# Order of the first loads in a hybrid decoder block: x tiles, forget slab and value slab behind named tiles

### Which function is being tuned?

```python
h = rmsnorm(x, norm_mix_g)                       # x: (4, 4096, 1024) float32
q, f, i, g, c_gate, b_gate, xb, gate_a, gate_b = split(h @ w_in)   # 4x512, 3x512, 2x1024
f = lb + (1 - lb) * sigmoid(f)                   # forget gate
o = recurrence(S_t = diag(f_t) S_{t-1} + (1 - f_t) v_t^T, o_t = S_t^T silu(q_t) / sqrt(128), v = i)
y_a = (rmsnorm(o) * silu(g)) @ w_branch_a
y_b = (b_gate * causal_conv3(c_gate * xb)) @ w_branch_b
x = x + (sigmoid(gate_a) * y_a + sigmoid(gate_b) * y_b) @ w_out
h2 = rmsnorm(x)
x = x + (silu(h2 @ w_ffn_gate) * (h2 @ w_ffn_up)) @ w_ffn_down     # 2816 wide
out = rmsnorm(x)
```

### Which lines change?

Loading. The first x tile is issued ahead of the constants; the fifth and sixth tile wait for the second and third. The third and fourth quarter of the forget slab wait for the first and second tile (before: both for the second). The value slab is cut in quarters that wait for the tiles 2, 3, 3 and 4, counted from 0 (before: one load that waits for tile 3). The three convolution slabs wait for the tiles 6, 8 and 10 (before: 7, 9 and 11).

Computing. The operand `hpre` is tracked by its four tiles, not as a whole. The forget projections of block 0 are made by 128 columns (four tiles times four heads times eight matmuls), those of block 1 by 256 columns, all ahead of the gates. The DMA rate that the scheduler assumes goes from 300 to 340 bytes per ns.

```diff
-DMA_RATE = 300.0e3
+DMA_RATE = 340.0e3
...
-            b_hpre.append(reg(f"hpre{i}b", "arena", O_OG + i * 8192, 8192))
+            b_hpre.append(reg_group([f"hpre{i}t{t}" for t in range(4)], "arena", O_OG + i * 8192, 8192))
...
-        P.dma("sp", lambda E: E.dma_start(out=cst[:], in_=cst_d), writes=[b_cst], chan=b_cst, nbytes=20000)
...
-                P.dma("sp", lambda E: E.dma_start(out=xt1[k], in_=src[row:row + 128, :]), writes=[b_xt1[k], xm[n]], chan=b_xt1[k])
+                P.dma("sp", lambda E: E.dma_start(out=xt1[k], in_=src[row:row + 128, :]), reads=[xm[n - 3]] if n in (4, 5) else [],
+                      writes=[b_xt1[k], xm[n]], chan=b_xt1[k])
...
-        for _ in range(NX):
+        load_more()
+        P.dma("sp", lambda E: E.dma_start(out=cst[:], in_=cst_d), writes=[b_cst], chan=b_cst, nbytes=20000)
+        for _ in range(NX - 1):
             load_more()
...
-        load_next([None, None, xm[1], xm[1]], 4)
-        load_next([xm[3]])
+        load_next([None, None, xm[0], xm[1]], 4)
+        load_next([xm[2], xm[3], xm[3], xm[4]], 4)
...
+        def mm_part(bk, sl, b_sl, m, rhs, b_rhs, c0, nc_):
+            def fn(E):
+                last = None
+                for c in range(8):
+                    o_ = (m * 8 + c) * 128
+                    last = E.matmul(pb(bk)[:, c0:c0 + nc_], lhsT=sl[:, o_:o_ + 128], rhs=rhs[:, c, c0:c0 + nc_],
+                                    start=(c == 0), stop=(c == 7), skip_group_check=True)
+                return last
+            P.op("pe", fn, reads=list(b_sl) + list(b_rhs), writes=[bk.buf], dur=8 * MMC * nc_ / T + 0.1)
...
         def pf_gen(i):
             sf, b_sf = slab("f")
-            hT, b_h = hpre[i % 2], [b_hpre[i % 2]]
+            hT, b_h = hpre[i % 2], b_hpre[i % 2]
+            fb = [F2_(), F2_()]
+            if i < 2:
+                g = 128 if i == 0 else 256
+                for c0 in range(0, T, g):
+                    for h in range(4):
+                        mm_part(fb[h // 2][h % 2], sf, [b_sf[h]], h, hT, b_h[c0 // 128:(c0 + g) // 128], c0, g)
             for pr in range(2):
                 A, b_A = Apool[(2 * i + pr) % 4]
-                gate_head(pr, sf, b_sf, hT, b_h, F2_(), A, b_A)
+                gate_head(pr, sf, b_sf, hT, b_h, fb[pr], A, b_A, i < 2)
...
-        load_next([xm[7]])
-        load_next([xm[9]])
-        load_next([xm[11]])
+        load_next([xm[6]])
         merge((seq(pf_gen(0), pv_gen(0)), 13.8), (norm_gen(hpre[1], hm(1)), 2.5))
+        load_next([xm[8]])
+        load_next([xm[10]])
```

More of the change, by code:

```diff
@@ L448, in reg, with reg_group @@
             return b
+        def reg_group(ns, space, off, size):
+            keep = len(spans)
+            out = []
+            for n in ns:
+                b = Buf(n)
+                for (s2, o2, z2, b2) in spans[:keep]:
+                    if s2 == space and off < o2 + z2 and o2 < off + size:
+                        b.al.append(b2)
+                        b2.al.append(b)
+                out.append(b)
+            for b in out:
+                spans.append((space, off, size, b))
+            return out
         def area(name, off, size, dt=BF16):
@@ L591, in build_nc, with need @@
         ch_sw = [[Buf(f"rsw{i}_{j}") for j in range(4)] for i in range(R)]
+        def need(b):
+            assert b.w is not None
+            return [b]
         def load_next(gates=(), ncut=1):
@@ L610, in load_next @@
                 P.dma("pool", lambda E, s=s, idx=idx, a=a, z=z: E.dma_start(out=ring[s][:, a:z], in_=w_d[idx][:, a:z]),
-                      reads=[gates[q]] if q < len(gates) and gates[q] is not None else [], writes=wb, chan=ch_sw[s][q],
+                      reads=need(gates[q]) if q < len(gates) and gates[q] is not None else [], writes=wb, chan=ch_sw[s][q],
                       nbytes=(z - a) * 512)
@@ L760, in norm_gen, with gate_head @@
             yield 0.5
-        def gate_head(pr, sl, b_sl, rhs, b_rhs, bk, A, b_A):
-            for q in range(2):
-                mm_fm(bk[q], sl, [b_sl[2 * pr + q]], 2 * pr + q, 8, 0, rhs, b_rhs)
+        def mm_part(bk, sl, b_sl, m, rhs, b_rhs, c0, nc_):
[7 more added lines that the diff above has]
+            P.op("pe", fn, reads=list(b_sl) + list(b_rhs), writes=[bk.buf], dur=8 * MMC * nc_ / T + 0.1)
+        def gate_head(pr, sl, b_sl, rhs, b_rhs, bk, A, b_A, done=False):
+            if not done:
+                for q in range(2):
+                    mm_fm(bk[q], sl, [b_sl[2 * pr + q]], 2 * pr + q, 8, 0, rhs, b_rhs)
             actf(A, bank2(bk[0]), AF.Exp, [bk[0].buf, bk[1].buf], b_A, scale=-1.0)
@@ L797, in vtile @@
             bk = F_()
-            mm_tok(bk, lambda c: hT[:, c, t * 128:(t + 1) * 128], [si[:, c * 512:(c + 1) * 512] for c in range(8)], b_si + b_h)
+            mm_tok(bk, lambda c: hT[:, c, t * 128:(t + 1) * 128], [si[:, c * 512:(c + 1) * 512] for c in range(8)], b_si + [b_h[t]])
             if eng == "act":
@@ L1242, in build_nc @@
         b_out = bufs("out", 16)
-        hm = lambda i: (lambda t: [b_hpre[i]])
+        hm = lambda i: (lambda t: [b_hpre[i][t]])
         mn = lambda b: (lambda t: [b_hT[b][t]])
@@ L1251, in build_nc @@
         drain(norm_gen(hpre[0], hm(0)))
-        P.op("dve", lambda E: E.tensor_copy(out=hcol[:, :, 0:1], in_=hpre[0][:, :, 1:2]), reads=[b_hpre[0]], writes=[b_hcol])
-        P.op("dve", lambda E: E.tensor_copy(out=hcol[:, :, 1:2], in_=hpre[0][:, :, 0:1]), reads=[b_hpre[0]], writes=[b_hcol])
-        load_next([xm[7]])
-        load_next([xm[9]])
-        load_next([xm[11]])
+        P.op("dve", lambda E: E.tensor_copy(out=hcol[:, :, 0:1], in_=hpre[0][:, :, 1:2]), reads=[b_hpre[0][0]], writes=[b_hcol])
+        P.op("dve", lambda E: E.tensor_copy(out=hcol[:, :, 1:2], in_=hpre[0][:, :, 0:1]), reads=[b_hpre[0][0]], writes=[b_hcol])
+        load_next([xm[6]])
         merge((seq(pf_gen(0), pv_gen(0)), 13.8), (norm_gen(hpre[1], hm(1)), 2.5))
+        load_next([xm[8]])
+        load_next([xm[10]])
         late_consts()
```

### What does the profiler show before the change?

The page is one execution under the profiler, slowest core; times in us unless marked ns, Lnnn a source line. Parts: engine busy times, 40 slices in busy tenths (PEclk is TensorE's granted clock), DMA queues, the critical chain, the costliest instruction groups (busy, mean ns, idle before and its releaser), DMA issues.

```text
span 1053.0 us, 14620 instructions; the slowest of 8 cores (1046.6 to 1053.0 us)
## 1 busy us (share of the span) xinstructions
PE 1003.1 (95%) x5163; PEld 481.7 (46%) x5264; DVE 464.0 (44%) x645; ACT 410.0 (39%) x698; POOL 21.5 (2%) x46
## 2 busy tenths in 40 slices
PE   1689999999999999999999999999999999999997
PEld 0354554454544545444444444444444444444443
DVE  4674686554757666435656332212212112232222
ACT  3574884366767584324343221111111111111111
POOL 1000000000000000000000000000000000000000
PEclk9999999999999999999999999999999999999999
DMA  9953235107000063464346654020221307332211
GB/s 187 235 162 117 58 85 88 32 1 121 1 1 1 1 97 64 87 114 120 100 131 137 168 106 77 4 41 1 41 40 25 57 7 194 106 115 100 80 60 60
DMA packets 19654, 84.84 MB, mean 81 GB/s; under 512 B 2304, under 2 KB 2304, under 8 KB 16256
## 3 DMA queue, kind: packets, MB, share of 16 engines
q0 software_dynamic: 5472, 33.03, 19.5%
q1 hardware_dynamic: 14112, 50.88, 15.2%
HBM read 100.16 MB, written 16.78 MB: 111 GB/s over the span
## 4 chain that ended last, share of the span: by engine, by line
PE 90%; DMA 4%; ACT 2%; issue 1%; DVE 1%; SPq 0%; ACTq 0%; DVEq 0%
PE pf L709 60%; PE pf L718 24%; DMA ring<-x_prev 2%; DMA arena<-x_main 2%; PE pf L736 2%; ACT arena L687 1%; PE pf L1104 1%; PE pf L925 1%; PE pf L1037 0%; PE pf L791 0%; PE pf L1078 0%; PE pf L865 0%; PE pf L1056 0%; PE pf L1076 0%; ACT stat L687 0%
## 5 line engine op out<-in xcount | busy, mean ns | idle before, releaser
L709 PE MATMUL pf<-hT,ring 128*128 128x512 bf16 x2627 | 597.4, 381 | 5.8 <-ACT stat L687 2.8
L709 PEld LDWEIGHTS pf<-hT,ring 128*128 128x128 bf16 x2688 | 262.4, 98 | 315.9 <-issue 10.4
L718 PE MATMUL pf<-ring,arena 128*128 128x512 bf16 x1064 | 240.6, 380 | 1.3
L718 PEld LDWEIGHTS pf<-ring,arena 128*128 128x128 bf16 x1088 | 106.2, 98 | 125.8 <-issue 1.3
L687 ACT ACTIVATE arena<-pf 128x512 f32<-128x512 f32 (+3 forms) x164 | 98.9, 643 | 103.3 <-PE pf L709 95.0
L687 ACT ACTIVATE rtmp<-pf 128x512 f32<-128x512 f32 (+1 forms) x89 | 52.9, 594 | 182.9 <-PE pf L709 181.1
L691 DVE TENSOR_TENSOR arena<-rtmp,pf 128x512 bf16<-128x512 f32 (+1 forms) x69 | 46.8, 678 | 136.6 <-PE pf L709 131.6
L709 PE MATMUL pf<-arena,ring 128*128 128x512 bf16 x372 | 93.8, 382 | 1.1 <-ACT arena L687 0.2
L687 ACT ACTIVATE rtmp<-hT 128x1024 bf16<-128x1024 f32 x16 | 16.9, 1057 | 125.1 <-DVE hT L691 125.1
L691 DVE TENSOR_TENSOR arena<-arena 128x512 bf16<-128x512 f32 (+2 forms) x62 | 55.5, 896 | 21.8 <-ACT arena L687 19.5
L691 DVE TENSOR_TENSOR hT<-pf,hT 128x512 f32<-128x512 f32 x32 | 22.1, 691 | 78.7 <-PE pf L718 78.7
(11 more groups left out here) (86 smaller groups left out, 600.0 us busy)
## 6 DMA issues: line engine op xcount, KB each, us to landing
ring<-wall POOLq DMA_DIRECT2D x26, 1024.0 KB, 12.2
ring<-x_prev SPq DMA_DIRECT2D x16, 512.0 KB, 9.1
ring<-x_main SPq DMA_DIRECT2D x16, 512.0 KB, 4.7
arena<-x_main SPq DMA_DIRECT2D x16, 512.0 KB, 5.6
x1spill<-arena SPq DMA_DIRECT2D x16, 512.0 KB, 4.2
hT<-x1spill SPq DMA_DIRECT2D x16, 512.0 KB, 3.3
out<-hT SPq DMA_DIRECT2D x16, 512.0 KB, 2.6
ring<-wall POOLq DMA_DIRECT2D x6, 512.0 KB, 6.9
```

What stands on the lines that cost most here:

```text
L709: last = E.matmul(pb(bk)[:, 0:ncol], lhsT=sl[:, o_:o_ + 128], rhs=rhs[:, c, :], start=(c == 0), stop=(c == kc - 1))
L718: last = E.matmul(pb(bk), lhsT=lhs(c), rhs=rhs_list[c], start=(c == 0), stop=(c == n - 1))
```

### What were the times without the change?

| | before |
|---|---|
| time, median of 3 | 1054.83 us (1054.6 to 1055.46) |
| profiled execution: time, span | 1054.57 us, 1053.0 us |
| spans of the eight cores | 1046.6 to 1053.0 us |
| TensorE busy (share of the span) | 1003.1 us (95%) |
| VectorE, ScalarE busy | 464.0 us (44%), 410.0 us (39%) |
| DMA: moved, mean rate over the span | 84.84 MB, 81 GB/s |

### What did the forecast say?

The prediction took the time as a DMA-bound start plus a fixed stretch of TensorE work. Work resuming 15 to 19 us sooner, less 4 to 6 us, left a gain of 12: 1043 us, range 1035 to 1050.

### What happened to the run time?

Change in run time: -0.65%.

The changed kernel takes 0.9935 of the time before, 95% interval 0.9911 to 0.9959: 1047.41 and 1049.03 us against a median of 1055.14 us, so 6.9 us less. Executions in which some cores ran with a lowered clock throughout, and such cores in the traces, are left out of every comparison and mean here; of three experiments only one or two executions are left, and their times carry no interval.

The account below looks back on a forecast made before the run.

Parts of the forecast that it names:

- Where the time is bound: Whole kernel: DMA engines bound the start; from about 45 us on TensorE is nearly always busy, a fixed stretch of work.
- Why the fourth tile was late: Start: fourth x tile first read at 23.27 us, since all six tiles and half the forget slab share the DMA engines.
- Forget projections of the first block done by 128 columns as its tiles come: First block: fourth tile at 15 to 17 us, first forget projections done at about 25 instead of 40.3 us.
- the value slab and two tiles more land by about 26: Start: 9.6 us of transfer landing by about 26 us; work that resumed at 44.87 resumes 15 to 19 us sooner.
- The deduction of 4 to 6 us for the second block: After the start: ScalarE can't be packed tighter and convolution slabs are needed sooner; 4 to 6 us off, 12 left.

### Why was the prediction right in direction and nearly twice too large?

**The main cause.** The kernel got 6.9 us faster (0.9935 of before) because one convolution slab, read as 2 MB at 3.19 us by mistake, no longer shares the DMA engines with the first x tiles. Holding back that slab alone, by moving one line of the kernel before, gave 1047.04 us, 0.9922 of before; the changed loads with that slab early again, projections by 512 columns, gave 1.0009. The forecast was a gain of 12 us, down to 1043 us, from the order of the tiles and quarters and from the projections in parts. None of these earned anything that the runs can show, and the slab stands nowhere in its sum: that the time fell, and into the range of 1035 to 1050 us, is luck.

**Where the time is bound: right.** The forecast said that the start is bound by the DMA engines and the rest by TensorE. Both traces have the engines full at the start, and up to 36 us the two kernels read the same amount. (From 45 to 80 us TensorE is not as busy as was said: 31.5 of 35 us before, 28.1 after, on the slowest core of each.) The queues from 0 to 36 us, first before, then after (packets, MB, share); q0 is GpSimd's, with the slabs, q1 that of the x tiles; q0 counts the bf16 that is written, so twice its MB are read:

```profile
q0 software_dynamic: 843, 3.09, 54.6%
q1 hardware_dynamic: 1221, 3.97, 40.1%
```
```profile
q0 software_dynamic: 1191, 2.42, 48.4%
q1 hardware_dynamic: 1571, 5.25, 46.2%
```

2 x 3.09 + 3.97 = 10.2 MB read before, 2 x 2.42 + 5.25 = 10.1 MB after. Nothing got faster in the transfers; two thirds of a slab made way for two and a half tiles of 512 KB.

**Why the fourth tile was late: wrong.** The forecast put the read at 23.27 us down to six tiles and half the forget slab sharing the engines. Those would have been done sooner; the load it missed was the third one in GpSimd's list. Without it, and with the six tiles still issued together, the fourth tile was read at 16.88 instead of 23.27 us. The Trainium skill, "DMA: Bandwidth & Descriptors", section "Queues, rings and completion order", says that each DMA engine takes turns between the queues that have work. The traces agree in that the slab on GpSimd's queue held up the tiles on the other: the seven tiles issued in the first 12 us took a median of 20.7 us to land beside the slab and 13.5 us with that slab alone held back (core 3 of both); how an engine chooses between queues they don't show. The forecast also took 30.34 us for the time at which the tile's transposed copy leaves VectorE; it begins then and ends at 31.56.

**Forget projections of the first block done by 128 columns as its tiles come: right as an event, no gain.** They were forecast to be done at about 25 us and were done at 26.7. But with 512 columns in place of the parts the kernel took 1047.05 us (0.9919 of before). The next work that needs a slab, the value matmuls of the first block, began at 36.0 us with the parts and at 35.8 without, because the value slab landed no sooner: without the parts all eight cores waited for it, with them six did. The shorter matmuls in the gaps also met a lower clock on four cores. On the slowest core the granted clock was 0.50 from 30 to 35 us, the 1.2 GHz level, after TensorE had worked only 2.74 of the 5 us before, and 24 matmuls of 256 columns took 5.28 us; on four other cores the clock stayed at 1.00 in that stretch, and the same 24 took 2.78 us.

**The term that failed: "the value slab and two tiles more land by about 26".** From it the forecast had the work behind the first projections resume 15 to 19 us sooner. The value matmuls began at 36.0 us on the mean of the cores, 9.9 us sooner than before. The sum counted what the first block needs as if it had the engines for itself. By 36 us the changed kernel had read 10 tiles (5.25 MB), not 6, and of a third slab 2.42 - 2 x 1.05 = 0.3 MB as written: 4 x 1.7 + 0.32 x 6.3 = 8.8 us of transfer more, an estimate by queue shares, and nearly the whole gap of 10 us. (The forecast's 6.3 us is for 1 MB; a slab is 1.05 MB, so 6.6 us.) Two runs bear on this account, and neither makes the value slab land sooner by much. With its quarters waiting for earlier tiles the values began at 35.6 us, and tile 8 came 1.0 us later. With the three convolution slabs held back, the first of them until 38.46 us instead of 28.45, the values began at 36.2 us: the tiles took the room, 5.83 MB of them by 36 us. No run held the tiles 6 to 9 back, so that they are what the term missed is worked out and not shown.

**The deduction of 4 to 6 us for the second block: too large, and from the wrong base.** Of the 9.9 us at the first value matmul, 8.4 were left at the end of the third convolution (196.8 to 188.5 us, means over the cores, rounded), after which the work of both kernels is the same. The forecast named ScalarE as the engine that can't be packed tighter; from 60 to 70 us ScalarE was busy 8.27 of 10 us in the changed kernel and VectorE 10.00. One loss is shown: ScalarE's list has an x tile ahead of gates that TensorE waits for, and that tile took 27 us to land beside two slabs. With the three convolution slabs held back by up to three tiles that wait (5.1 us on the slowest core, 2.8 on the mean) went, and the third convolution ended 2.8 us sooner. How much of it the slowest core keeps, 1046.46 us in one execution, stays open. Behind the third convolution nothing more is lost on the mean: the cores need between 851 and 856 us for the rest in both kernels, and their mean span in the two profiled executions falls from 1050.6 to 1042.4 us, by 8.2. The time is that of the slowest core, and there 6.9 us are left; why one core is slower than another is not shown.

### What carries over to other kernels?

A wait that a program builds from names can be empty: check in the trace that a load is issued after what it is said to wait for, and count the issues and their sizes in the first microseconds, since a load that nobody needs yet can hold up what is needed first: here one slab cost 8 us. Where the transfers are full, sum the bytes of all that is in flight, not of what the next step needs. And before work is cut into parts to begin sooner, look at what the work behind it waits for: here a first projection 9 to 18 us sooner brought next to nothing, as the next slab landed no sooner.

### What was not expected of the hardware?

An x tile of 512 KB, 1.7 us of the engines' time by the queue shares, took 27.23 us from issue to landing when the slabs of the convolution came after it. The chain of waits of the changed kernel, and its slab issues up to 36 us (the only slab of 1,024 KB among them is the one issued at 28.45 us):

```profile
23.55 27.23 DMA ring<-x_main
```
```profile
ring<-wall POOLq DMA_DIRECT2D x1, 1024.0 KB, 15.0
```

So a later issue can overtake: that slab, issued 4.9 us after the tile and on another queue, landed at about 28.45 + 15.0 = 43.5 us, and the tile at 50.8. With the slabs held back, the tile landed at about 39.7 us.
